# Feed-forward of a two-block transformer: three passes of 6, 8 and 8 gated tiles in place of two of 12 and 10

### Which function is being tuned?

```python
h = rmsnorm(x, norm2[l])
up = dwconv_centred(h @ w_up[l], conv_w[l], conv_b[l])     # 1024 -> 2 * 2816, convolution over 3 tokens
gate, val = up[..., :D_FF], up[..., D_FF:]
x = x + (jax.nn.silu(gate) * val) @ w_down[l]              # 2816 -> 1024
```

### What does the change do?

`HALVES` gets three entries, and what named the second pass by its number now names the last one. The loads, the layout of the weights in memory, the plan of the PSUM banks and the loops of all engines follow from `HALVES`.

```diff
--- before.py
+++ after.py
@@ -27,7 +27,7 @@
 HD = 64
 MEM = 256
 FT = 22
-HALVES = ((0, 12), (12, 10))
+HALVES = ((0, 6), (6, 8), (14, 8))
 BIAS_ROW = 640
 SEQF = 258
 SLOT = 2 * 2 * 516
@@ -47,7 +47,7 @@
 
 
 B1_CHUNKS = 19
-B2_FIRST, B2_CHUNKS = DEPTH * B1_CHUNKS, 12 + 12 + 8 + 10 + 8
+B2_FIRST, B2_CHUNKS = DEPTH * B1_CHUNKS, 12 + FT + KD * len(HALVES)
 
 
 def mem_chunk(l, half):
@@ -1527,7 +1527,7 @@
                         glu(i, first, UP_WIDTH)
                     glu(0, nf - 2, nf * P)
                     c0 += nf
-                    if h == 0:
+                    if h + 1 < len(HALVES):
                         with act.Fori(0, 3) as i:
                             for s in range(2):
                                 round_weights(i, c0 + 2 + s, nf * P)
@@ -1540,11 +1540,11 @@
                     if l + 1 < DEPTH:
                         if k + 2 == KD:
                             round_chunk(b2_chunk(l + 1, 0))
-                        prepare_norm(lambda k: ("down", l, 1, k), "g1", l + 1, k)
+                        prepare_norm(lambda k: ("down", l, h, k), "g1", l + 1, k)
                         if k + 1 == KD:
                             round_chunk(b2_chunk(l + 1, 1))
                     else:
-                        wait_taken(act, ("down", l, 1, k))
+                        wait_taken(act, ("down", l, h, k))
                         act.dma_start(out[k], xt[:, k, :]).then_inc(S("stored"), 16)
             act.wait_ge(S("stored"), 16 * KD)
 
@@ -2041,11 +2041,11 @@
                         chain.leave((nf - first) // 2)
                     for k in range(KD):
                         add_residual(("down", l, h, k), k)
-                        if h == 1 and l + 1 < DEPTH and k >= 2:
+                        if h + 1 == len(HALVES) and l + 1 < DEPTH and k >= 2:
                             square_sum(2 * l + 2, k - 1)
-                        if h == 1 and l + 1 < DEPTH and k >= 1:
+                        if h + 1 == len(HALVES) and l + 1 < DEPTH and k >= 1:
                             x_lo(k - 1, ("g1", l + 1))
-                    if h == 1 and l + 1 < DEPTH:
+                    if h + 1 == len(HALVES) and l + 1 < DEPTH:
                         square_sum(2 * l + 2, KD - 1)
                         x_lo(KD - 1, ("g1", l + 1))
```

### What did one profiled run look like?

One profiled execution on the slowest core, in us unless ns is written; L12 is line 12 of the kernel. 1 busy time (PEld: TensorE's weight loads), 2 busy tenths in 40 slices (PEclk: granted clock), 3 DMA queues, 4 the chain that ended last, 5 costly groups with the idle time before them and its releaser, 6 DMA issues.

```text
span 1679.2 us, 23418 instructions
## 1 busy us (share of the span) xinstructions
PE 1623.9 (97%) x8698; PEld 1303.6 (78%) x8698; DVE 802.3 (48%) x1428; ACT 698.6 (42%) x1152; POOL 683.0 (41%) x514
## 2 busy tenths in 40 slices
PE   7999999899899999999999999999999999999999
PEld 6876678787667778778888888887877788888887
DVE  7427564403765367655554034425665555304540
ACT  4445552535545355544343133432554444213431
POOL 3533306442431433535443444445444543444433
PEclk9999999999999989999999999999999999999999
DMA  7322113222220322212222332134121232232222
GB/s 274 104 76 71 58 53 124 95 83 77 76 62 17 113 77 82 77 51 100 92 85 93 106 101 100 62 113 132 52 77 54 97 100 94 84 101 97 100 91 85
DMA packets 26878, 150.67 MB, mean 90 GB/s; under 512 B 3888, under 2 KB 4144, under 8 KB 12912
## 3 DMA queue, kind: packets, MB, share of 16 engines
q1 hardware_dynamic: 23968, 142.78, 25.1%
q10 hardware_dynamic: 2832, 6.84, 1.1%
HBM read 142.66 MB, written 2.10 MB: 86 GB/s over the span
## 4 chain that ended last, share of the span: by engine, by line
PE 67%; issue 19%; POOL 9%; DVE 3%; DMA 1%; ACT 1%; POOLq 0%; ACTq 0%; SPq 0%; DVEq 0%
PE ring L606 60%; POOL w_lo L586 9%; PE outs L678 2%; PE ring L658 1%; PE scores L658 1%; DMA xt<-in_x 1%; PE ring L687 1%; PE scores L687 1%; PE ring L701 1%; DVE probs_t L1642 0%; DVE mix_l L1860 0%; PE ring L735 0%; DVE xt L1812 0%; ACT w_hi L1148 0%; DVE row_sum L1683 0%
## 5 line engine op out<-in xcount | busy, mean ns | idle before, releaser
L586 POOL TENSOR_TENSOR w_lo<-w_stage,w_hi 128x258 fp32r<-128x258 f32 (+6 forms) x478 | 660.6, 1413 | 975.8 <-ACT w_hi L1148 575.8
L606 PE MATMUL ring<-xh,w_lo 128*128 128x512 f32 x1296 | 516.6, 399 | 25.2 <-DVE w_lo L1572 11.0
L606 PE MATMUL ring<-xl,w_hi 128*128 128x512 f32 x1296 | 510.2, 394 | 0.0
L606 PE MATMUL ring<-xh,w_hi 128*128 128x512 f32 x1296 | 507.2, 391 | 0.0
L606 PEld LDWEIGHTS ring<-xh,w_lo 128*128 128x128 f32 x1296 | 244.4, 189 | 91.4 <-issue 16.9
L606 PEld LDWEIGHTS ring<-xh,w_hi 128*128 128x128 f32 x1296 | 244.3, 188 | 54.7
L606 PEld LDWEIGHTS ring<-xl,w_hi 128*128 128x128 f32 x1296 | 244.9, 189 | 49.0 <-issue 0.5
L1503 ACT ACTIVATE w_hi<-w_stage 128x2048 fp32r<-128x2048 f32 (+2 forms) x70 | 116.6, 1666 | 154.8 <-PE ring L606 154.8
L1513 ACT ACTIVATE g<-ring,convw 128x512 f32<-128x512 f32 x88 | 68.2, 779 | 238.9 <-DVE ring L2017 238.9
L1148 ACT ACTIVATE w_hi<-w_stage 128x2064 fp32r<-128x2064 f32 (+2 forms) x85 | 127.5, 1514 | 73.8 <-PE ring L606 63.7
L1997 DVE TENSOR_TENSOR xt<-xt,ring 128x512 f32<-128x512 f32 x48 | 33.0, 688 | 233.2 <-PE ring L606 233.2
(11 more groups left out here) (292 smaller groups left out, 2166.7 us busy)
## 6 DMA issues: line engine op xcount, KB each, us to landing
w_stage<-in_mixed SPq DMA_DIRECT2D x62, 1032.0 KB, 4.8
w_stage<-in_up SPq DMA_DIRECT2D x44, 1024.0 KB, 4.8
w_stage<-in_down SPq DMA_DIRECT2D x16, 768.0 KB, 4.3
w_stage<-in_down SPq DMA_DIRECT2D x16, 640.0 KB, 3.8
xt<-in_x ACTq DMA_DIRECT2D x4, 512.0 KB, 11.6
g<-q SPq DMA_DIRECT2D x16, 128.0 KB, 2.4
out_t<-xt ACTq DMA_DIRECT2D x8, 256.0 KB, 2.0
mem_f<-in_mem SPq DMA_DIRECT2D x1, 1024.0 KB, 9.8
```

The costliest lines, as they stand in the source:

```text
L586: ins = nc.gpsimd.tensor_tensor(w_lo[:, slot, cols], source[:, cols], w_hi[:, slot, cols].bitcast(F32), ALU.subtract)
L606: ins = nc.tensor.matmul(o, lhs, rhs, start=start, stop=stop, skip_group_check=True)
```

### How long did it take before?

| | before |
|---|---|
| median of 3 runs | 1680.38 us (1680.32 to 1680.81) |
| profiled execution, span | 1679.2 us |
| TensorE busy | 1623.9 us, 97% |
| VectorE, ScalarE, GpSimd busy | 802.3, 698.6, 683.0 us |
| DMA traffic | 150.67 MB, 90 GB/s |
| up chunks, KB each | 44 of 1024.0 |
| down chunks, KB each | 16 of 768.0 and 16 of 640.0 |

### Faster or slower?

| | before | after |
|---|---|---|
| median | 1680.6 us (1680.32 to 1681.03) | 1714.05 us (1712.85 to 1716.85) |
| span of the profiled execution | 1679.2 us | 1712.8 us |
| TensorE busy | 1623.9 us | 1638.2 us |

A forecast was written before the change was run, and what follows sets the result against it. TensorE was taken as the feed-forward's limit, at clock 1.00. Border waits of 5.9 and 4.9 us per layer, 21.6 in two layers, plus 1.6 at layer 0's end and loop tenths: about 24 us, 1704 us (1697 to 1709, 8 of 10).

The forecast's parts named there:

- TensorE is the limit: Feed-forward stage: TensorE busy all 59.00 us between 911 and 970 us; 8 more residual adds per layer are off the path.
- The tenths that were set aside for loops: Extra loops of the added pass: they may cost some tenths of a us each.
- Gating into down: Border from gating to first down tile: short tiles don't hide the 6.38 us until the last act_l; 5.9 us per layer.
- Down into the next pass: Border from last down tile to next pass: first up chunk's split takes 7.2 us; 3.1 and 1.8 open, 4.9 per layer.
- At the end of layer 0: Split behind layer 0's last down tile: 0.23 us late behind 6.85 us, 1.6 us later still behind 5.5.
- The sum of waits as the whole price: Border stalls added at their own length, granted clock 1.00: 21.6 us in two layers, about 24 us in all.
- Only the touched stages were in the sum: The sum of about 24 us held feed-forward borders, the end of layer 0 and extra loops, nothing for layer 1's mixer.
- The other side: Narrower down chunks shorten splits and gating tail enough to hide every new border; time stays about 1680 us; same 0.02.

### Why was the prediction wrong?

Measured was 33.4 us slower; forecast were 24 us, at most 28.4 (1709 us). The main cause of the outcome, as forecast, is TensorE idle at the borders between passes, 21.6 us of new idle time; the miss is the lower clock, which the forecast had at nothing and which took about 9.5 us. With both kinds of border wait inside a layer removed from the three-pass kernel (rounding and split of each first up chunk cut to 768 of 2048 columns, gating arithmetic to 64 of 512 tokens), the feed-forwards took 363.89 and 364.91 us, against 363.76 and 364.84 with two passes and 377.88 and 377.59 with three.

- **TensorE is the limit, and the extra residual adds, loops and smaller loads are off the path.** Right. In the kernel with both waits removed these are all still there, and the two stages are within 0.15 us of the old time. The tenths that were set aside for loops weren't there.
- **Gating into down: the last gated tile is ready 6.38 us behind the start of the first down tile (the gating tail), of which 8 gated tiles hide 4.8 us and 6 hide 3.4; 5.9 us per layer.** Right. The tail was 6.47 us, and the waits 2.87, 1.39 and 1.40 us in layer 0, 5.7 in sum (layer 1: 5.6). With the gating arithmetic cut to 64 tokens the kernel took 1697.8 us in place of 1714.05, and a wait of 0.18 us was left.
- **Down into the next pass: 7.2 us of rounding and split behind a tile of 4.1 or 5.5 us; 3.1 and 1.8, 4.9 us per layer.** Right: 2.94 and 1.62 us (7.2 less 5.5 is 1.7, a slip of a tenth). With this rounding and split narrowed to 768 columns and the load unchanged the kernel took 1701.2 us, and these waits were gone. At the end of layer 0 the forecast added 1.6 us to the 0.23 that were there, but its own tiles, 6.85 and 5.5 us, give 1.35 more, 1.6 in all; 1.60 in all was measured. The mechanism was right, the term 0.2 us too large.
- **The sum of waits as the whole price.** This step failed: the waits were priced at their own length, from a stage at a clock of 1.00, and the clock was taken to stay there. Behind 2.87 and 2.94 us of idle time in layer 0 and 2.92 in layer 1, the granted clock was 0.50 for 3.4 us, and matmuls took 0.63 us and started 0.42 us apart in place of 0.39 and 0.23; behind the 2.76 us of layer 1 they did not. By the distance of their starts each of these three stretches costs 1.5 to 1.7 us, 4.7 in sum. The same 1586 matmuls are shown busy 3.9 and 2.7 us longer; the 1.9 us over the 4.7 stand at the waits themselves, where the profile models how a matmul ends. The old kernel with waits of 3.05 and 2.99 us put in, one for each layer, showed the same: a granted clock of 0.83 and 0.86 around them, and each feed-forward 4.9 us longer.
- **Only the touched stages were in the sum.** This failed too. The mixer of layer 1, untouched, was 6.15 us longer, of which 1.4 is the wait at its start and the rest a clock of 0.95 against 0.99. Removing that one wait from the three-pass kernel gave 1710.0 us in place of 1714.05, and a mixer of 175.38 us in the profiled execution. Putting one of 1.47 us into the old kernel gave 1685.9 against 1680.8 us, with six of ten runs at 1685.8 or more and four at 1682.9 or less. So the wait raises the time by more than its length in most runs, but that it does so through the slow form of this stage is not shown: of five profiled kernels with a wait of about 1.5 us there, two had the slow form (181.5 us) and three did not (175.9 to 176.4), and the old kernel with a wait in each layer had it (180.73) with only 0.2 us there. What brings it on in one run is open.
- **The other side, narrower chunks shortening the gating tail.** It did not come: the tail was 6.47 us against 6.38, since its operations run over 512 tokens whatever the chunk.

In numbers: of the 33.6 us between the two profiled spans, 21.6 are new idle time at the borders, nearly what was forecast, and 1.9 more, beside the same waits, are shown as busy. The lower clock took 4.7 us in the two feed-forwards and about 4.8 in the mixer; neither was in the sum. 0.6 us was lost ahead of these stages.

The Trainium skill, in TensorE: Matmul & The Clock Gate, section "What's actually happening", says that the array has two rates, 1.2 and 2.4 GHz, and falls to the lower one by how busy it has lately been. The trace agrees: the granted clock is 1.00 or 0.50 in every record, and 0.50 follows idle time, as behind the 2.87 us at the first border. Its section "Wait — 56ns, not 53.3ns?" gives 426.7 ns from start to start for 512 columns at the lower rate; the trace has 0.42 us.

### What carries over to other kernels?

Cutting a long accumulation into more passes leaves the products alone, but every border has to hide the fixed latency of what feeds the first tile and of what prepares the next pass; compare each with the length of the shortest tile beside it. Where TensorE is the limit, price a wait of 3 us at more than its length, here 4.9 us (one of 2.76 us brought no lower clock, those of 2.87 to 3.05 did), and look for the clock also in later stages that the change doesn't touch. To test such a sum, cut the latencies (narrower operations) and leave the passes: if the old stage time comes back, here within 0.15 us, nothing else was in it.

### What did the runs show of the hardware?

In the feed-forwards of the eight profiles, eleven waits of TensorE lasted 2.87 to 3.05 us, and behind each one the granted clock was 0.50 for 3.4 us or more. Three of 2.76 or 2.77 us and all of 1.3 to 1.6 us were followed by a clock of 1.00.

After some half-clock stretches the matmuls did not come back to their old pace. In the run with the first up chunk split over 768 columns, 60 us of layer 0 behind such a stretch held 259 matmuls, and in after the same 60 us held 264, both at a granted clock of 1.00 (before, 59 us held 259). First that run, then after:

```profile
900.00:960.00 60.00, 60.00 (x259) 48.72 (x258) 31.24 (x45) 24.68 (x29) 25.64 (x6) 1.00 0.21 72
```

```profile
900.00:960.00 60.00, 60.00 (x264) 49.23 (x263) 29.33 (x42) 23.70 (x28) 24.23 (x6) 1.00 0.26 88
```

That is 0.232 us for each matmul against 0.227, 2%, and it lasted until the next wait of TensorE, 124 us later. It accounts for some 2 us in a pass and is part of the spread of these runs. The same slower pace stands in layer 1 of the kernel without the wait at the end of layer 0, and in both layers of the one with 64 tokens (258 or 259 matmuls in 60 us); its cause wasn't tried.

The mixer of layer 1 (its mixing part, ahead of the feed-forward) has two forms with the same instructions. With the gating on 64 tokens and the first up chunk's split on 768 columns it ran at a clock of 0.72 and 0.63 in two stretches, of which the old kernel with the wait at the end of layer 0, at nearly the same times, shows 1.00 and 0.88. The three-pass kernel with both cuts, then that one:

```profile
1226.00:1238.00 12.00, 11.46 (x75) 8.67 (x77) 4.73 (x12) 4.08 (x11) 5.51 (x8) 0.72 0.21 69
1263.00:1277.00 14.00, 13.51 (x71) 11.23 (x72) 7.61 (x12) 6.34 (x10) 4.08 (x6) 0.63 0.01 2
```

```profile
1226.00:1238.00 12.00, 11.69 (x106) 8.91 (x106) 7.23 (x19) 5.84 (x16) 5.56 (x8) 1.00 0.22 72
1263.00:1277.00 14.00, 12.61 (x55) 10.18 (x54) 11.73 (x18) 7.63 (x12) 7.93 (x8) 0.88 0.00 1
```

The two stages took 181.47 and 175.87 us, each behind a wait of about 1.5 us: one kernel's time, read from a single run, is uncertain by some 5 us here.
